# SyncE's copies of freshly cast weight pieces to DRAM, issued four pieces later in its order of reloads

**Profile.** One profiled execution on the slowest core, in us unless ns is written; L12 is line 12 of the kernel. 1 busy time (PEld: TensorE's weight loads), 2 busy tenths in 40 slices (PEclk: granted clock), 3 DMA queues, 4 the chain that ended last, 5 costly groups with the idle time before them and its releaser, 6 DMA issues.

```text
span 2875.9 us, 48338 instructions; the slowest of 8 cores (2864.5 to 2875.9 us)
## 1 busy us (share of the span) xinstructions
PE 2735.5 (95%) x16568; PEld 1383.7 (48%) x16568; DVE 1584.5 (55%) x3138; ACT 1470.6 (51%) x2568; POOL 161.3 (6%) x307
## 2 busy tenths in 40 slices
PE   4589998999999999999999999999999999999998
PEld 2345454454544545454454545445454544545443
DVE  1646454465565656555565655556566555656522
ACT  2456365374554627455462745546274554627341
POOL 2011111010000000000000000000000000000000
PEclk9789999999999999999999999999999999999999
DMA  9699879888657657464765856475575657566553
GB/s 173 126 191 185 170 190 230 192 210 230 225 178 227 209 165 252 152 218 171 230 210 165 260 154 212 170 232 200 168 257 154 212 176 238 195 173 216 160 177 109
DMA packets 267534, 558.35 MB, mean 194 GB/s; under 512 B 140304, under 2 KB 140432, under 8 KB 266016
## 3 DMA queue, kind: packets, MB, share of 16 engines
q1 hardware_dynamic: 223808, 392.61, 44.1%
q0 software_dynamic: 43488, 162.65, 23.9%
HBM read 534.80 MB, written 57.70 MB: 206 GB/s over the span
## 4 chain that ended last, share of the span: by engine, by line
PE 87%; DMA 5%; ACT 2%; issue 2%; DVE 2%; SPq 0%; POOL 0%; another core or an unknown queue 0%; ACTq 0%; DVEq 0%; POOLq 0%
PE pb L338 38%; PE pb L531 29%; PE pb L504 8%; PE pb L382 8%; DMA wsl<-wout_s 2%; DMA wsl<-w_down 2%; DMA hidT<-w_ada 1%; PE pb L450 1%; PE pb L463 1%; DVE S L1062 1%; PE pb L430 1%; PE pb L332 1%; ACT pb L774 1%; PE pb L395 1%; PE pb L459 0%
## 5 line engine op out<-in xcount | busy, mean ns | idle before, releaser
L338 PE MATMUL pb<-u2T,wsl 128*128 128x512 bf16 x4096 | 931.0, 379 | 1.0 <-ACT hidT L778 1.0
L531 PE MATMUL pb<-wsl,hidT 128*128 128x512 bf16 x4096 | 897.1, 380 | 5.8 <-DMA wsl<-w_down 3.7
L531 PEld LDWEIGHTS pb<-wsl,hidT 128*128 128x128 bf16 x4096 | 397.6, 98 | 485.0 <-issue 14.1
L338 PEld LDWEIGHTS pb<-u2T,wsl 128*128 128x128 bf16 x4096 | 389.4, 98 | 438.1 <-issue 1.4
L778 ACT ACTIVATE hidT<-pb 128x512 bf16<-128x512 f32 x512 | 302.3, 596 | 254.5 <-DVE pb L985 230.7
L981 DVE TENSOR_TENSOR pb<-pb,gbc 128x512 f32<-128x512 f32 x256 | 177.5, 698 | 370.9 <-PE pb L531 304.4
L338 PE MATMUL pb<-ucT,wsl 128*128 128x512 bf16 x1536 | 346.6, 385 | 9.0 <-ACT ucT L827 4.0
L1062 DVE SCALAR_TENSOR_TENSOR S<-S,decs,pb 128x128 f32<-128x128 f32 x1024 | 287.1, 344 | 53.6 <-DVE S L1062 26.5
L985 DVE TENSOR_SCALAR pb<-pb 128x512 f32<-128x512 f32 x256 | 178.2, 696 | 202.7 <-PE pb L338 202.7
L504 PE MATMUL pb<-wsl,ucT 128*128 128x512 bf16 x1024 | 231.7, 387 | 15.3 <-DMA wsl<-wout_s 15.3
L338 PEld LDWEIGHTS pb<-ucT,wsl 128*128 128x128 bf16 x1536 | 151.8, 99 | 196.0 <-issue 19.6
(11 more groups left out here) (121 smaller groups left out, 2165.9 us busy)
## 6 DMA issues: line engine op xcount, KB each, us to landing
wsl<-wup_s SPq DMA_DIRECT2D x216, 512.0 KB, 6.4
wsl<-wdn_s SPq DMA_DIRECT2D x216, 512.0 KB, 4.1
wsl<-win_s SPq DMA_DIRECT2D x140, 512.0 KB, 4.8
xh<-x POOLq DMA_DIRECT2D x64, 512.0 KB, 6.3
wsl<-wout_s SPq DMA_DIRECT2D x60, 512.0 KB, 3.6
out<-xh POOLq DMA_DIRECT2D x60, 512.0 KB, 6.9
wsl<-w_up POOLq DMA_DIRECT2D x40, 512.0 KB, 13.4
wsl<-w_down POOLq DMA_DIRECT2D x40, 512.0 KB, 13.2
```

Source lines behind the costliest of these rows:

```text
L338: i = e.matmul(pb[bank][:], lhsT=W8(n, k, off, 128), rhs=row(srcT, k), start=k == 0, stop=k == 7)
L531: i = e.matmul(pb[j][:], lhsT=V(hidT, k * TT + j * 128, [[1, 128]]), rhs=W4(n, k % 4), start=k == 0, stop=k == 31)
```

**Timings so far.**

- median of 3 runs: 2879.25 us (2874.94 to 2879.62)
- the profiled execution: 2877.51 us
- span of its slowest core (core 3): 2875.9 us; all cores 2864.5 to 2875.9
- TensorE matmul busy: 2735.5 us, 95% of the span
- VectorE, ScalarE, GpSimd busy: 55%, 51%, 6%
- HBM traffic over the span: 206 GB/s
- casts of w_up and w_down: 40 + 40, 13.4 and 13.2 us from issue to landing (median)
- keeps: 46
- reloads: 632, 3.6 to 6.4 us from issue to landing (medians)

**Computes.**

```python
u   = rmsnorm(h) * (1 + sc_a) + sh_a
proj = u @ w_in                      # 1024 x 2560: q | f | v | g | pooling value
mix = concat(hgrn2(q, f, v, g), pool_mixer(p)) @ w_out   # 1024 x 1024
h   = h + gt_a * mix
u   = rmsnorm(h) * (1 + sc_m) + sh_m
h   = h + gt_m * (square(relu(u @ w_up)) @ w_down)       # 1024 x 4096 and 4096 x 1024
return rmsnorm(h)
```

**Modification.** In `loads`, SyncE's walk through the pieces, each keep is moved four pieces down the list. At place n of the list SyncE now first issues the reload of piece n, if it is one, and then the keep of piece n - 4, if that one is kept. Nothing else changes: the same transfers, the same waits, the same semaphores, the same order among the keeps and among the reloads.

```diff
             def loads(n0, n1):
+
                 for n in range(n0, n1):
                     if not casted(pieces[n]):
                         load_(n)
-                    elif stored(pieces[n]):
-                        keep(n)
+                    m = n - 4
+                    if m >= 0 and casted(pieces[m]) and stored(pieces[m]):
+                        keep(m)
```

**Forecast.** Matmuls fill 95% of the span, core 3 ends last, and full DMA engines decide the sum. Middle of turn 1 wins 3.3 us, its end loses 2.8, turn 2 wins 4.2: 2879.2 - 4.7 = 2874.5 us, range 2865 to 2883.

**After the run.** New time over old: 0.9979, so close to no change.

The changed kernel takes 2871.95 us (median of 12 runs) against 2879.6 us for the kernel before, measured beside it (12 runs). The ratio of the undisturbed runs is 0.9979, with a 95% interval of 0.9971 to 0.9987: 0.21% faster, about 6 us (the two medians, over all runs, are 7.7 us apart). The forecast was 2874.5 us. (Some runs of either kernel were disturbed, with one die at a lower clock; they are left out of every ratio here.)

What follows compares the result with a forecast made beforehand.

Steps and rivals of the forecast that it cites:

- (e): Middle of turn 2: earlier w_out reloads win 4.2 us on core 3; dn2.1 loses 5.0 of 5.2 us of room.
- (a): Middle of turn 1 on core 3: waits and lower clock before the change, 14.3 us together, as what could be won.
- (c): Middle of turn 1: w_out waits and their clock go, 9.2 us; three SyncE transfers end 12 us after dn1.0's landing.
- (b): Middle of turn 1: three transfers of 1.7 us delay dn1.0 by 5.1 us; wait 8.5 us, clock loss some 2.5.
- (d): End of turn 1: three early reloads put 5.1 us ahead of dn1.15, which has 2.3 us of room; 2.8 us lost.
- (f): GpSimd, turns 1 and 2: casts behind later keeps, dn1.4 5 us later, stay covered; cost 0, 5 us without cover.
- The engines aren't full: Rival, turns 1 and 2: early reloads fit between other transfers and no cast is late; about 2866 us, chance 0.27.
- Casts pushed back, reloads no sooner: Rival at dn1.0, dn1.15 and dn2.1: casts late, half the w_out waits stay; 8.3 us slower, 2887.5 us, chance 0.13.
- It does nothing: Rival, turns 1 and 2: wins and losses cancel on the last core; 2879 us, within 1 us, chance 0.15.

**Why the prediction was right, and where it wasn't.**

**The cores**. A sixth of a per cent was forecast and a fifth came; the sign, the size and the range hold. The way there doesn't. Turn 1 was to get about 0.5 us shorter and turn 2 about 4; on core 3 it was 4.2 and 0.7, the other way round. Of the signs that the prediction named, the wait for w_down near the end of turn 1 didn't appear, and a wait for w_down in the middle of turn 2 did, by which it had said that (e) falls. So the close total is in good part luck. The sum for core 3 was 4.7 us and its span fell by 6.6: 2.6 of these are turn 0, which is no effect of the change, 4.2 turn 1, 0.7 turn 2, and 0.8 were lost in turn 3. The last core was core 7 by 0.6 us and not core 3, as forecast; which core is last changes from one execution to the next.

**(a) and (c), the w_out waits.** Right. They are gone from turn 1, with the clock behind them; the output projection starts at 497.1 and meets no wait. I had dn1.2 landing at 493 against a need at 495; it landed at 489.9, and no matmul waited for it.

**(b), what it costs.** The landing of dn1.0 moved by 5.1 us on core 3 (102.7 to 107.8 after the turn's start), and its wait is 8.5 us. Both are the forecast numbers. The parts are less so: the two reloads cost 2.2 us each and the keep of up1.2 some 0.6, not 1.7 three times; two errors that met. The clock after the wait cost 5.68 - 3.62 = 2.1 us, forecast 2.5.

**(d), the end of turn 1.** This step was mis-sized: 2.8 us were to be lost and nothing was. The reloads of in3.2, in3.0 and up2.0 did go out early, at 533.7 to 540.7. But dn1.15's cast took 19.3 us, not 17.8: 1.5 us more on core 3 (2.7 on the mean, 17.8 after 15.1) where I had 5.1, and no core waited for it. On core 3 it landed 0.8 us before its need, where it had 2.3. I had taken all three reloads as coming ahead of dn1.15. They share with it instead, and two of the three landed after it, at 550.9 and 552.1 against 549.9. The DMA queues of core 3 show the sharing (packets, MB, share of 16 engines), before from 543 to 553 us, after from 540 to 550:

```profile
q0 software_dynamic: 353, 1.31, 83.0%
q1 hardware_dynamic: 210, 0.75, 19.8%
```

```profile
q0 software_dynamic: 234, 0.83, 51.5%
q1 hardware_dynamic: 398, 1.46, 50.1%
```

The casts' queue fell from 83% to half and SyncE's rose to half. The Trainium skill (DMA: Bandwidth & Descriptors, "Queues, rings and completion order") says that each DMA engine goes round the queue rows that have work, one packet at a time, and here the trace agrees, with 51.5% beside 50.1%. By that rule a burst on SyncE's queue takes at most every second turn while it lasts, so a cast that is nearly done loses a part of the burst only. The mechanism is real all the same. Where dn1.15 had no room left, with the x loads moved, its cast took 7.8 us longer with late keeps than without (23.7 against 15.9, one chip), and TensorE waited for it by 3.4 us on the mean.

**(e), the middle of turn 2.** This is the step that failed. The w_out waits went, 4.2 us on core 3. But dn2.1 landed 7.3 us later in its turn, not 5.0. The cast on core 3, against 22.2 us before:

```profile
wsl<-w_down POOLq DMA_DIRECT2D x1, 512.0 KB, 29.5
```

Its room was 5.2 us, so TensorE waited 2.2 and lost 1.7 of clock: 4.2 won became 0.7 by the turn's length. The forecast took 6.8 us for four reloads, which was near, and gave back 1.8 for idle engines after 660 us, which was wrong: the cast landed late by 7.3 us all the same. Why nothing came back isn't shown; at 1.7 us per reload, against the 2.2 measured in turn 1, the price was low too. The errors of (d) and (e) nearly cancel on core 3: 2.8 us that weren't lost, 3.5 that weren't won.

**(f), casts behind keeps.** dn1.4 is cast at 492.7, 3.3 us later (5.9 in its turn), behind the keep of dn1.0, and no matmul waits for it. Right.

**The rivals.** *The engines aren't full* falls: dn1.0 lands later with the reloads put ahead of it (103.0, 107.2, 111.6, the last two on one chip) and 15 to 18 us sooner with eight x transfers taken away. *Casts pushed back, reloads no sooner* has its first half: casts are pushed back, at three places. Its second half fails: three transfers of SyncE behind dn1.0's landing ended 13 us after it (496.3 - 483.2), where it needed over 18, and a transfer ahead of dn1.0 cost 2.2 us, where it needed 3. *It does nothing* is outside the interval.

**What to carry to other kernels.**

An in-order queue that waits for a transfer holds up everything behind it, and moving the wait down the list is worth only what was already due: here two moved keeps gave the whole gain and the other 44 none that can be measured. Before moving a transfer ahead in a stretch where the engines are full, name the transfer that it pushes back and that one's room. In turn 1 dn1.0 had no room, so two reloads ahead of it cost TensorE their full price, and that paid, as they took 9.7 us out of the output projection (23.7 to 14.0). In turn 2 the pushed cast overran its 5.2 us of room, and the waits that went were worth no more than the one that came. What isn't due, such as the x loads ahead of dn1.0, belongs behind what is. By the turns of one chip that was worth more than the order of the keeps: it took 10.6 us from turns 1 and 2 of the old order, late keeps 5.0 from turn 1.

**What was not expected of the hardware.**

A cast costs more of the engines than its size on the page tells. From 432.2 to 440 us of the trace of before only packets of casts ran on core 3; a keep was issued at 435.8, but moved nothing before 440 (packets, MB, share of 16 engines):

```profile
q0 software_dynamic: 314, 1.16, 100.4%
```

That is 6.8 us per MB, so 3.5 us for a piece of 512 KB as it is counted, against the 1.7 us of a reload or a keep in the earlier trace rows. Turn 1 gives nearly the same from its whole length. Its two queues, from 378 to 566.4 us before the change, and from 374.3 to 553.1 us on core 3 of the kernel with two late keeps and the x loads moved:

```profile
q0 software_dynamic: 6192, 22.55, 64.4%
q1 hardware_dynamic: 4350, 15.85, 24.7%
```

```profile
q0 software_dynamic: 6180, 22.54, 68.9%
q1 hardware_dynamic: 4260, 15.55, 25.7%
```

Both come to 168 or 169 us of all 16 engines. Of the first queue's 121 us, 12 transfers of x and of the output take an estimated 17, at the 1.4 us that they take in turn 3 (9.9% of 167.2 us, by themselves on this queue). The other 105 us are 32 casts, 3.3 us each. So the engines need 169 us for a turn that took 178.8 on core 3 of the fastest kernel, and they have room at its start: their share there is 0.69 up to 400 us and 0.99 from then to the end. The stretch behind 400 us is at the limit of what its engines can move, the whole turn isn't; no run moved casts into its start to see what that gives.
